# A transformer block on Trainium2: all 33 feed-forward weight halves cast in chunks 0 and 1, and stored as bf16 in chunk 1

## The chip, the cores and the metric

The kernel runs on the 8 cores of one Trainium2 chip. Each core has its own batch element and does all of its work; nothing is exchanged. The metric is the device time of the slowest core in microseconds (us).

## The reference

One residual block, for x of 8 x 4096 x 1024 in float32. What matters here is the order of the parts and, for the change, the last two lines, whose weights are 1024 x 5632 and 2816 x 1024:

```python
h = _rmsnorm(x, g_mix)
bc, cc, vc, q, k, va, gc_pre, ga_pre = split(h @ w_in)
y_c = _short_conv_mixer(bc, cc, vc, conv_w) @ w_conv_out
y_a = _diff_attention(q, k, va, ...) @ w_attn_out        # block-causal, 4 heads x 2
x = x + (sigmoid(gc_pre + b) * y_c + sigmoid(ga_pre + b) * y_a) @ w_o
gt, up = split(_rmsnorm(x, g_ffn) @ w_gate_up)
x = x + (silu(gt) * up) @ w_down
```

## The kernel before

**Tiling.** A core's 4096 positions go in 8 chunks of 512 (T). The weights come as 61 "halves" of 128 x 2048 float32 (1 MB) in the DRAM tensor `wblk`; on chip a half is bf16 (0.5 MB) and lies in one of the 7 slots of `wS` (NW = 7). Halves 28 to 49 are gate and up (one half has the eight gate and the eight up tiles of one feed-forward column block), 50 to 60 are down, packed so that a half serves one or two of the eight output blocks.

**Order of the work.** One list, `tb.order`, sets the order on every engine: each engine's program walks it and emits what is its own. The kinds that matter: K, V, Q, CV (input projections, lines 693 to 713), S and P (attention, lines 764 and 781), GC, GA, CO, AO, WO (gates, branch outputs, output projection), G and U (gate and up, line 746), D0, D1, D2 (down, line 753, three pieces per output block). Projections of chunk j+2, the down stage of chunk j and the attention of chunk j+1 are woven into each other, so a "stage" below is a stretch of the time axis: chunk 0's gate/up stage runs from about 261 to 353 us, its down stage from 368 to 451; chunk 1's from 516 to 613 and from 631 to 706.

**Weights: cast, store, load.** A half's first use in a chunk makes a load number n; the slots are given out in order to whichever came free first, which for most of the feed-forward means that load n takes the slot of load n-7. There are two ways for a half to arrive. A *cast* (line 646, issued by POOL on queue q0) reads the float32 half from `wblk` and writes bf16 into the slot. A *load* (line 592, issued by SP on q1) reads the bf16 half from the scratch tensor `wsc`. A *store* (line 582, SP, q1) writes the slot to `wsc`; SP issues it at the half's first use in the list, once the cast has landed. Which of the three happen is set in `Tables.__init__`:

```python
self.cast.append(hf not in stored and hf not in MAIN)
if self.cast[n]:
    ...
    if hf not in LATE or hf in passed:
        stored.add(hf)
        ...
    passed.add(hf)
```

So a half that is not LATE is cast and stored in chunk 0 and loaded from chunk 1 on. A LATE half is cast in chunk 0 without a store, cast again and stored in chunk 1, and loaded from chunk 2 on. MAIN halves (0 to 11) are kept in other tiles for chunks 0 and 1 and have code of their own.

**Waits.** Before a slot is written again, POOL (cast) or SP (load) waits for the last matmul that reads the old half, and, if the old half was stored, for that store to have landed. Both engines run in order, so what stands behind such a wait waits too. POOL also does the seven additions per chunk for the second norm (line 658). SP also has the x tiles (line 604, `xs`; each waits until ACT has normalised the tile before, line 823), the residual tiles (line 626, `xr`), the spill of the first residual (line 629) and the outputs (line 633). There are three `xr` tiles (NXR = 3); after an output SP waits until it has landed before it fills that tile again:

```python
else:
    done = sum(1 for m in range(n - NXR + 1) if m % NXR == slot and tb.xkey[m][0] == "D")
    sp.wait_ge("xo%d" % slot, 16 * done)
```

Of the kernel before, what the change touches and what calls it, by code (L numbers as in the profile page):

```python
# [26 lines left out]
H_AO, H_WO, H_GU, H_DN, NH = 22, 24, 28, 50, 61  # L27
# [11 lines left out]

NW = 7  # L40
MAIN = [H_K, H_K + 1, H_Q, H_Q + 1, H_V, H_V + 1] + [H_CONV + n for n in range(6)]
LATE = [h for h in range(H_GU, NH) if h % 2 == 1]
NXR = 3
XAT = 9
VW = 130
# [289 lines left out]
class Tables:  # L335


    def __init__(self):
# [56 lines left out]
        for n, (hf, r) in enumerate(self.loads):  # L395
            slot = self.slot[n]
            self.cast.append(hf not in stored and hf not in MAIN)
            if self.cast[n]:
                casts[slot] += 1
                self.landed.append(("c%d" % slot, 16 * casts[slot]))  # L400
                if hf not in LATE or hf in passed:
                    stored.add(hf)
# [851 lines left out]
```

## Time and profile before

| | us |
|---|---|
| median of 3 runs | 2311.08 |
| lowest, highest of the 3 | 2309.65, 2671.97 |
| the profiled execution's own time | 2312.49 |
| its span on the slowest core | 2311.4 |
| spans of the eight cores | 2301.3 to 2311.4 |

The profile shows one execution on its slowest core. Busy times are of engines: PE is TensorE, DVE VectorE, ACT ScalarE, POOL GpSimd, SP SyncE. The DMA share is the mean busy share of the core's 16 DMA engines. In `wS<-wblk` the name on the left is written and that on the right is read; sizes are those of the bf16 side. "To landing" is the time from the issue of a DMA to its completion. A wait is put down to what ended it.

### The profile page before, as it was taken

To read this page: it belongs to the slowest core of one execution; us is meant where nothing else is said; L and a number is where in the kernel's file an instruction comes from. 1 tells how busy PE (TensorE), PEld (TensorE's weight loads), DVE (VectorE), ACT (ScalarE), POOL (GpSimd) and SP (SyncE) were. 2 spreads that over 40 slices of the span, in tenths; PEclk is the share of its full clock that TensorE was granted. 3 is DMA by queue.
4 is the path that set the end of the run, shared out by engine and by line. 5 is a ranking of instruction groups with operands and counts; after the bars stand their busy time and mean duration, and the time that the engine had idled before them with its cause. 6 is when DMAs were issued, how large, how long until landed. Compare 5 with 4: busy or idle time off the path is not lost.

```text
span 2311.4 us, 47568 instructions; the slowest of 8 cores (2301.3 to 2311.4 us)
## 1 busy us (share of the span) xinstructions
PE 2181.1 (94%) x16719; PEld 1153.8 (50%) x17024; DVE 1071.7 (46%) x2453; ACT 1044.2 (45%) x1761; POOL 113.1 (5%) x140
## 2 busy tenths in 40 slices
PE   5878899899999999999999999999999999999899
PEld 2434445455454555555554555555555545555344
DVE  6775545544455544535446344453444353222332
ACT  3543443145433554355543555535565446664110
POOL 1001110010001000010000100001000001000100
PEclk9989999999999999999999999999999999999899
DMA  9764998778576534564345543445333454224644
GB/s 188 162 208 115 226 206 188 215 204 196 168 219 206 171 128 130 192 192 140 118 142 171 183 137 111 137 158 183 120 119 107 138 171 136 83 89 148 208 159 151
DMA packets 120840, 371.15 MB, mean 161 GB/s; under 512 B 13344, under 2 KB 14240, under 8 KB 120480
## 3 DMA queue, kind: packets, MB, share of 16 engines
q1 hardware_dynamic: 109264, 327.70, 43.6%
q0 software_dynamic: 11344, 40.38, 11.1%
q8 instruction: 143, 2.34, 0.4%
q14 instruction: 89, 0.73, 0.1%
HBM read 341.81 MB, written 66.58 MB: 177 GB/s over the span
## 4 chain that ended last, share of the span: by engine, by line
PE 78%; DVE 6%; DMA 6%; issue 5%; ACT 4%; SPq 1%; DVEq 0%; ACTq 0%; POOL 0%; POOLq 0%
PE bank L746 22%; PE bank L713 15%; PE bank L753 11%; PE ob L781 10%; PE sc L764 6%; PE bank L699 6%; PE bank L730 3%; PE bank L718 2%; PE bank L724 2%; DMA out<-xr 2%; DMA wsc<-wS 1%; ACT Pb L890 1%; DMA xr<-xT 1%; ACT oS L902 1%; DMA big<-x 1%
## 5 line engine op out<-in xcount | busy, mean ns | idle before, releaser
L746 PE MATMUL bank<-h,wS 128*128 128x512 bf16 x2696 | 633.7, 381 | 18.1 <-DVE big L1149 5.7
L890 ACT ACTIVATE Pb<-sc 128x768 bf16<-128x768 f32 (+3 forms) x576 | 519.5, 950 | 193.0 <-PE sc L764 191.9
L746 PEld LDWEIGHTS bank<-h,wS 128*128 128x128 bf16 x2816 | 266.3, 98 | 293.1 <-issue 19.7
L713 PE MATMUL bank<-h,wS 128*128 128x512 bf16 x1551 | 371.7, 384 | 10.5 <-DMA wS<-wsc 5.3
L781 PE MATMUL ob<-Vs,Pb 128*128 128x129 bf16 x4224 | 333.6, 221 | 8.4 <-ACT oS L898 8.1
L753 PE MATMUL bank<-big,wS 128*128 128x512 bf16 x1350 | 319.0, 381 | 4.3 <-ACT scrU L849 0.8
L781 PEld LDWEIGHTS ob<-Vs,Pb 128*128 128x128 bf16 x4224 | 261.3, 98 | 103.7 <-issue 17.6
L1141 DVE SCALAR_TENSOR_TENSOR scrM<-scrM,bank 128x512 f32<-128x512 f32 x176 | 120.9, 687 | 305.1 <-ACT scrM L883 304.8
L713 PEld LDWEIGHTS bank<-h,wS 128*128 128x128 bf16 x1600 | 152.7, 99 | 188.3 <-issue 24.5
L883 ACT ACTIVATE scrM<-bank 128x512 f32<-128x512 f32 x176 | 104.8, 595 | 268.0 <-PE bank L746 267.0
L753 PEld LDWEIGHTS bank<-big,wS 128*128 128x128 bf16 x1408 | 133.8, 98 | 144.4 <-issue 6.7
L764 PE MATMUL sc<-qT,kT 64*128 64x128 bf16 x4224 | 170.1, 217 | 13.0 <-ACT Pb L890 9.9
L764 PEld LDWEIGHTS sc<-qT,kT 64*128 64x128 bf16 x4224 | 119.3, 94 | 124.8 <-issue 121.1
L1149 DVE TENSOR_TENSOR big<-bank,scrM 128x512 bf16<-128x512 f32 x176 | 121.7, 692 | 128.7 <-PE bank L746 118.5
L658 POOL TENSOR_TENSOR scrM<-scrM 128x512 f32<-128x512 f32 x56 | 71.0, 1268 | 1554.9 <-ACT scrM L870 1554.2
L1154 DVE SCALAR_TENSOR_TENSOR xr<-bank,xr 128x512 f32<-128x512 f32 x64 | 44.2, 691 | 213.7 <-PE bank L753 213.2
L699 PE MATMUL bank<-wS,h 128*128 128x512 bf16 x553 | 131.3, 381 | 1.2
L730 PE MATMUL bank<-mixT,wS 128*128 128x512 bf16 x491 | 116.1, 383 | 5.9 <-DVE mixT L1120 2.5
L863 ACT ACTIVATE scrM<-bank,small 128x512 f32<-128x512 f32 x64 | 44.0, 687 | 169.5 <-PE bank L713 163.7
L1128 DVE SCALAR_TENSOR_TENSOR big<-bank,xr 128x512 f32<-128x512 f32 x56 | 38.7, 692 | 127.3 <-PE bank L730 94.9
L1054 DVE TENSOR_TENSOR scrZ<-bank,tabs 128x512 f32<-128x512 f32 x64 | 44.2, 690 | 107.0 <-ACT scrM L830 106.7
L898 ACT COPY oS<-ob 128x258 f32<-128x258 f32 x128 | 48.0, 375 | 87.3 <-PE ob L781 86.9
(135 smaller groups left out, 1728.9 us busy)
## 6 DMA issues: line engine op xcount, KB each, us to landing
wS<-wsc SPq DMA_DIRECT2D x400, 512.0 KB, 3.9
wS<-wblk POOLq DMA_DIRECT2D x65, 512.0 KB, 8.8
wsc<-wS SPq DMA_DIRECT2D x49, 512.0 KB, 9.3
xr<-xT SPq DMA_DIRECT2D x64, 256.0 KB, 4.7
xr<-x1s SPq DMA_DIRECT2D x64, 256.0 KB, 3.9
out<-xr SPq DMA_DIRECT2D x64, 256.0 KB, 3.7
x1s<-big SPq DMA_DIRECT2D x56, 256.0 KB, 5.2
xs<-x SPq DMA_DIRECT2D x26, 512.0 KB, 5.0
```

The lines of the kernel that those rows point to most:

```text
L658: nc.gpsimd.tensor_tensor(out=scrM[:, 0, :], in0=scrM[:, 0, :], in1=scrM[:, 1 + i % 2, :], op=ALU.add).then_inc(sm["xa"], 1)
L699: ins = nc.tensor.matmul(bank(*key)[:], lhsT=h1[:, j % 2, k, i * 128:(i + 1) * 128], rhs=w512(b0 + k // 4, j, k % 4), start=(k == 0), stop ...
L713: ins = nc.tensor.matmul(bank(*key)[:], lhsT=w_(hf, j, o + k), rhs=h1[:, j % 2, k, :], start=(k == 0), stop=(k == 7))
L730: ins = nc.tensor.matmul(bank(*key)[:], lhsT=w_(H_WO + i // 2, j, (i % 2) * 8 + k), rhs=mixT[:, k, :], start=(k == 0), stop=(k == 7))
L746: ins = nc.tensor.matmul(bank(*key)[:], lhsT=w_(H_GU + i, j, o + k), rhs=h2[:, k, :], start=(k == 0), stop=(k == 7))
L753: ins = nc.tensor.matmul(bank("D", j, i)[:], lhsT=w_(H_DN + m // 16, turn(kind, j, i), m % 16), rhs=big[:, k, :], start=(k == 0), stop=(k ...
L764: ins = nc.tensor.matmul(sc[k % 2][:, n, m * 128:(m + 1) * 128], lhsT=kT[n * 64:(n + 1) * 64, h, kt * 128:(kt + 1) * 128], rhs=qT[n * 64:( ...
L781: ins = nc.tensor.matmul(ob[:, n * 129:(n + 1) * 129], lhsT=Pb[:, i % 4, n, m * 128:(m + 1) * 128], rhs=Vs[:, kt, h, 0:129], start=(is_fir ...
L883: nc.scalar.activation(out=scrM[:, i % 3, :], in_=bank(*key)[:], func=AF.Tanh, scale=0.5).then_inc(sm["tf"], 1)
L890: nc.scalar.activation(out=Pb[:, k % 4, :, 0:w], in_=sc[k % 2][:, :, 0:w], func=AF.Exp, scale=0.125).then_inc(sm["ex"], 1)
L1141: nc.vector.scalar_tensor_tensor(out=scrM[:, i % 3, :], in0=scrM[:, i % 3, :], scalar=1.0, in1=bank(*key)[:], op0=ALU.add, op1=ALU.mult).t ...
L1149: nc.vector.tensor_tensor(out=big[:, i, :], in0=bank(*key)[:], in1=scrM[:, i % 3, :], op=ALU.mult).then_inc(sm["bg"], 1)
```

## The change

One line: which halves are LATE. Before, the 16 odd ones of 28 to 60; after, all 33.

```diff
-LATE = [h for h in range(H_GU, NH) if h % 2 == 1]
+LATE = list(range(H_GU, NH))
```

The 17 even halves (28, 30, ... 60) are therefore not stored in chunk 0, and in chunk 1 they are cast and stored where they were loaded. The number of stores stays 49; casts into `wS` go from 65 to 82, loads from `wsc` from 400 to 383. PE, DVE and ACT keep their instructions and their order.

POOL from the end of chunk 0's output projection to the end of its list, before and after (L658 are the additions, L646 the casts; x32 are those of chunk 0's feed-forward):

```order
 L658 TENSOR_TENSOR scrM<-scrM 128x512 x2
 L646 DMA wS<-wblk 128x2048 x32
-L658 TENSOR_TENSOR scrM<-scrM 128x512 x7
-L646 DMA wS<-wblk 128x2048 x16
+L658 TENSOR_TENSOR scrM<-scrM 128x512 x5
+L646 DMA wS<-wblk 128x2048
+L658 TENSOR_TENSOR scrM<-scrM 128x512 x2
+L646 DMA wS<-wblk 128x2048 x32
 L658 TENSOR_TENSOR scrM<-scrM 128x512 x42
```

In chunk 1 the run of 16 casts has become 33, the first of which stands ahead of the last two additions.

SP in chunk 1's gate/up stage, before (L604 is an x tile, L582 a store, L592 a load):

```order
L604 DMA xs<-x 128x1024
L592 DMA wS<-wsc 128x2048
L582 DMA wsc<-wS 128x2048
L592 DMA wS<-wsc 128x2048
L582 DMA wsc<-wS 128x2048
L592 DMA wS<-wsc 128x2048
L604 DMA xs<-x 128x1024
L582 DMA wsc<-wS 128x2048
L592 DMA wS<-wsc 128x2048
L582 DMA wsc<-wS 128x2048
L592 DMA wS<-wsc 128x2048
L604 DMA xs<-x 128x1024
```

The same stretch after:

```order
L604 DMA xs<-x 128x1024
L582 DMA wsc<-wS 128x2048 x4
L604 DMA xs<-x 128x1024
L582 DMA wsc<-wS 128x2048 x5
L604 DMA xs<-x 128x1024
L582 DMA wsc<-wS 128x2048 x5
L604 DMA xs<-x 128x1024
L582 DMA wsc<-wS 128x2048 x2
L592 DMA wS<-wsc 128x2048
```

Between two x tiles there were stores and loads in turn; there are now runs of four and five stores and no load.

## Rows read from the trace of the kernel before

**Rows 1.** The page: span, and busy time of each engine

```profile
span 2311.4 us, 47568 instructions; the slowest of 8 cores (2301.3 to 2311.4 us)
...
PE 2181.1 (94%) x16719; PEld 1153.8 (50%) x17024; DVE 1071.7 (46%) x2453; ACT 1044.2 (45%) x1761; POOL 113.1 (5%) x140
```

**Rows 2.** The page, 40 slices: DMA share, tenths

```profile
DMA  9764998778576534564345543445333454224644
```

**Rows 3.** Windows: length, each engine's busy us, PEclk, DMA share, GB/s

```profile
238.00:349.00 111.00, 105.20 (x665) 52.26 (x677) 58.12 (x147) 47.81 (x92) 14.78 (x25) 0.98 1.01 205
368.00:440.00 72.00, 66.29 (x386) 32.44 (x393) 36.36 (x93) 17.26 (x42) 4.51 (x9) 0.95 0.86 211
497.00:608.00 111.00, 106.31 (x766) 55.24 (x777) 56.30 (x142) 52.54 (x95) 6.09 (x12) 0.98 0.76 190
613.00:631.00 18.00, 17.95 (x127) 9.07 (x127) 10.12 (x21) 8.88 (x16) 0.08 (x1) 1.00 0.33 79
631.00:703.00 72.00, 71.27 (x473) 36.32 (x480) 37.62 (x96) 21.67 (x49) 2.04 (x4) 1.00 0.77 222
```

**Rows 4.** Timeline, chunk 0 down stage, SP and the waiting PE instruction

```profile
375.08 0.34 SPq L633 DMA_DIRECT2D out<-xr  x1
...
416.12 0.39 SPq L633 DMA_DIRECT2D out<-xr  x1
423.55 0.32 SPq L626 DMA_DIRECT2D xr<-x1s  x1
424.03 0.32 SPq L592 DMA_DIRECT2D wS<-wsc  x1
...
445.82 0.38 SPq L633 DMA_DIRECT2D out<-xr  x1
...
429.10 1.44 PE L713 MATMUL bank<-h,wS 128*128 128x512 bf16 x3 [5.29 <-DMA wS<-wsc]
```

**Rows 5.** Waits of PE, 238 to 349 us, the longest in total

```profile
PE bank L746 <- DVE big L1149: 1.2, 2, 0.9
```

**Rows 6.** DMA queues and issues, and POOL's wait for stores, 238 to 349 us

```profile
q0 software_dynamic: 3244, 11.85, 69.3%
q1 hardware_dynamic: 3386, 10.72, 30.8%
...
wS<-wblk POOLq DMA_DIRECT2D x23, 512.0 KB, 11.7
...
POOL wS L646 <- DMA wsc<-wS: 32.2, 5, 14.3
```

**Rows 7.** DMA queues and issues, 497 to 608 us

```profile
q1 hardware_dynamic: 4338, 15.22, 39.7%
...
wS<-wblk POOLq DMA_DIRECT2D x11, 512.0 KB, 7.2
```

**Rows 8.** DMA issues, 368 to 440 us: the outputs

```profile
out<-xr SPq DMA_DIRECT2D x7, 256.0 KB, 7.9
```

**Rows 9.** DMA queues, issues, 631 to 703 us; first and last output

```profile
q0 software_dynamic: 576, 2.10, 16.6%
...
out<-xr SPq DMA_DIRECT2D x8, 256.0 KB, 5.8
...
637.52 0.34 SPq L633 DMA_DIRECT2D out<-xr  x1
...
700.94 0.34 SPq L633 DMA_DIRECT2D out<-xr  x1
```

**Rows 10.** Timeline of POOL, two of chunk 1's casts

```profile
520.13 0.53 POOL L646 DMA_DIRECT2D wS<-wblk  x1 [6.14 <-PE bank L746]
...
579.49 0.53 POOL L646 DMA_DIRECT2D wS<-wblk  x1 [7.97 <-PE bank L746]
```

**Rows 11.** Timeline of SP, the x tiles in chunk 1's gate/up stage

```profile
532.69 0.33 SPq L604 DMA_DIRECT2D xs<-x  x1
...
557.30 0.33 SPq L604 DMA_DIRECT2D xs<-x  x1
```

## The prediction

> **What bounds the kernel now.** I read the span and the busy shares first [rows 1]: TensorE (PE) is busy 94% of 2311.4 us, no other engine much over 50%. A change that touches only DMAs can therefore give or take only what PE spends waiting for them. The slices come next [rows 2]: the DMA engines are at nine tenths or more in the first slices, where the weights are cast, and at three to five tenths later. So the places to read are the feed-forward stages of chunks 0 and 1, the only ones where line 646 casts. I cut them by the windows [rows 3]. Chunk 0's gate/up stage (238 to 349 us) has DMA at 1.01, chunk 1's (497 to 608) at 0.76. Chunk 0's down stage (368 to 440) has 0.86 and only 66.29 us of PE in 72; chunk 1's (631 to 703) 0.77 and 71.27 of 72. The waits of PE in chunk 0's down stage name the cause: 5.3 us, once, for a weight load [rows 4]. In chunk 0's gate/up stage no DMA is among PE's waits, although the DMA engines never rest there; the largest is 1.2 us [rows 5]. What the reader is to see: a full DMA queue alone costs PE nothing, because the weights are asked for seven halves ahead; a late answer costs.
>
> **What the change does.** LATE goes from the 16 odd halves of 28 to 60 to all 33. The 17 even ones lose their store in chunk 0, and in chunk 1 each is cast again (POOL, line 646) where it was loaded as bf16 (SP, line 592), and stored then (line 582). From chunk 2 on nothing changes. PE, DVE and ACT have the same instructions in the same order.
>
> **Prices.** In the window 238 to 349 queue q0 moved 11.85 MB, 22.6 halves of 0.524 MB, in 69.3% of 111 us [rows 6]: 76.9 us, so a cast takes 3.40 us of all 16 engines. In 497 to 608 q1 moved 15.22 MB in 39.7% of 111 us [rows 7]: 44.1 us for 29 halves, 1.52 us each, load or store alike. A cast in place of a load is 1.88 us dearer, and the store comes on top: 3.40 us more per even half in chunk 1, 57.8 us for 17, against 17 x 1.52 = 25.8 us taken from chunk 0. Neither is a time of the kernel until PE waits for it.
>
> **Chunk 0, gate/up.** The 11 even halves of this stage lose 11 x 1.52 = 16.7 us of DMA, so 1.01 x 111 falls from 112 to 95 us (0.86). PE waits for no DMA there today, so the gain is 0. POOL's waits for stores go too (32.2 us in 5 [rows 6]); they delay casts, and casts arrive in time now.
>
> **Chunk 0, down.** Six stores go: 0.86 x 72 = 62 us becomes 53 (0.73), which is under chunk 1's 0.77 of today, a stage without a stall. How the stall arises: SP runs in order, and after each of the eight D2 results it sends the output and then holds until it has landed before it reloads the xr tile. One such hold is 423.55 - 416.12 = 7.4 us, and behind it stood the weight load issued at 424.03 for which PE began only at 429.10 [rows 4]. The outputs take 7.9 us to land in chunk 0 [rows 8] and 5.8 us in chunk 1 [rows 9]. The eight outputs go out from 375.08 to 445.82, 70.7 us, in chunk 0, and from 637.52 to 700.94, 63.4 us, in chunk 1, which has the more attention work between them [rows 4, 9]. I take the difference, 7.3 us, as the price of the congestion (it has the 5.3 us, and the clock below full behind them: 0.95 in the window [rows 3]). Gain: 7 us, with bounds 0 (the stall is due to the casts, which stay) and 9.
>
> **Chunk 1, gate/up.** The 111 us from 497 to 608 hold 11 casts now and would hold 22.6: 76.9 us. The q1 work stays at 44.1, since even halves' loads become stores. Sum 121 us of DMA in 111 us, 10 us over. Does PE see it? Cast of half i is issued when half i-7 is done, six halves before its use. The pace of a half is (579.49 - 520.13) / 14 = 4.24 us (those two casts were released by U 0 and U 14) [rows 10], so the lead is 25.4 us. A cast under a full queue took 11.7 us to land [rows 6]; with the 10 us of backlog at the end of the stage 21.7, still inside the lead. What eats lead is the store: a slot is cast into again only once its store has landed, and in the new order SP issues the stores in runs of 4, 5, 5 behind the x tiles, which it sends 25 us apart (532.69, 557.30) [rows 11]. A run of five stores shares the engines with the casts, so its last lands about 2 x 5 x 1.52 = 15 us after 532.69 and 557.30; that half's own use ends at about the same time (U 8 near 554, the stores done near 548 to 551). Late reissues of 3 to 8 us for the first of a run come out, each inside the lead. I take 2 us, with bounds 0 (as chunk 0 at 1.01 shows) and 21 (no lead left: 22 halves at 3.40 + 1.52 + 0.28 for the x tiles = 5.20 us each, less the 4.24 of today). Then 613 to 631 is a stretch at 0.33 of DMA [rows 3], in which the backlog drains.
>
> The Trainium skill (HBM Reference, Specifications) puts a core's effective share at 358 GB/s when both cores of a pair stream. By that page, as an estimate, a half that is cast (1.05 MB read) and stored (0.52 MB written) needs 4.4 us, and with the x tiles the stage would be about 9 us over without a lead, instead of 21. The rows' 3.40 + 1.52 us are dearer, and the measurement decides; no run here shows the share itself.
>
> **Chunk 1, down.** Four casts moved 2.10 MB in this window [rows 9]; five more are issued in it: 5 x 3.40 = 17 us on 0.77 x 72 = 55.4, so 72.4 us of DMA in 72. The two stages of today give a scale: 0.77 costs nothing, 0.86 costs 7.3 us, so 81 us per unit of share. SP's holds point the same way. If the stage grows by s, the share is 72.4/(72+s), and s = 81 x (72.4/(72+s) - 0.77) gives s = 9.5. Bounds: 0 (the loads that PE needs now have less in q1's way in front of them: stores are issued as soon as their cast has landed) and 19 (81 x 0.24, no relief by growth). I take 10. SP has a new wait here as well: a store is issued in order once its cast has landed, with outputs and loads behind it; where a cast is late PE waits for the same cast anyway, so I add nothing.
>
> The Trainium skill (DMA: Bandwidth & Descriptors, Queues, rings and completion order) says that each engine takes turns between the queues that have work, a packet at a time. By that rule outputs and loads on q1 would not stand behind the whole backlog of casts in q0, and the growth stays nearer to 0 than to 19. The trace agrees in part: outputs landed in 7.9 us in chunk 0 against 5.8, not in tens of us.
>
> **Queues moved past.** One cast of chunk 1 now stands between the fifth and sixth of the seven additions on POOL (line 658). The sums behind it are waited for by XS, but the cast is released by WO 5, which ends before the square that the next addition needs: 0.
>
> **Sum.** -7 + 2 + 10 = +5 us on the profiled execution, whose own time is 2312.5 us (span 2311.4); the median of the runs shown is 2311.1, 1.4 below. Predicted: 2317 us, 0.2% over, and its own range 2308 to 2330.
>
> **Rivals.**
> B, hidden: chunk 1's stages absorb the casts by their lead, as chunk 0's gate/up stage does at 1.01. For it: that stage. Against: the down stage of chunk 0 stalled already at 0.86. Time: 2312.5 - 7 = 2305 us.
> C, the slots serialize (slower): in chunk 1 each slot goes cast, use, store, cast, and nothing in the lead is left, so the gate/up stage runs at 5.20 us a half and the down stage grows without relief: 21 + 19 - 7 = +33, 2346 us. For it: POOL already waited up to 14.3 us for one store with every second half stored [rows 6]. Against: it needs store wait and landing together over 25.4 us. It decides from the point at which casts land after the U before their use. With all of the 57.8 us on the path and no gain in chunk 0 the end would be 2370, its tail.
> D, nothing: chunk 0's stall comes from the casts and stays, chunk 1 absorbs: 2312.
>
> **Chances.** Forecast 0.48, B 0.20, C 0.20, D 0.12. A measurement of this kernel can tell about 2% (46 us: under 2265, over 2357) from no change. Nothing here reaches the lower bound, as the largest gain is 9 us: 0.01. Over the upper one lies only C's tail: 0.05. Within 2%: 0.94. The range 2303 to 2342 holds the forecast, B, D and the nearer half of C.
>
> **What would show it.** Right: chunk 0's outputs spaced as chunk 1's today (about 63 us over eight) and no PE wait for a weight load there; DMA at about 0.86 and 0.73 in chunk 0's two stages and near 1.0 in both of chunk 1's; outputs landing in over 7.9 us in chunk 1's down stage, with one or two PE waits of 3 to 8 us for a load or cast there, and none in the gate/up stages; chunks 2 to 7 unchanged. Wrong: PE waits for wblk casts in chunk 1's gate/up stage (C); no wait in chunk 1's down stage (B); chunk 0's stall still there (D).

## The result and the profile after

The changed kernel takes 1.0065 times as long as before, 95% interval 1.0041 to 1.0089: about 15 us more (9.5 to 20.6). The profiled execution took 2326.39 us, against 2312.49 before. (Some executions of either kernel, with one die at a lower clock, are up to some 360 us longer; they are left out of this ratio and of all below, which leaves two executions of the changed kernel.) The forecast was 2317, inside a range of 2303 to 2342. So the direction and the class (no change by 2%) came out, and the size was three times the forecast 5 us.

The table below is the main reading of this study: for each core the first matmul of line 753 (down) and the end of the last one in chunks 0, 1 and 2, from the timeline of PE, and the mean of the eight cores. What lies behind chunk 2's down stage is 1.8 us shorter after, and with it the stretches add up to the mean span of the cores, 2305.4 and 2317.1 us.

| us, mean of 8 cores | before | after | difference |
|---|---|---|---|
| start of chunk 0's down stage | 368.8 | 369.1 | +0.3 |
| chunk 0's down stage | 72.4 | 64.0 | -8.4 |
| from there to chunk 1's down stage (its gate/up stage lies in it) | 189.9 | 199.6 | +9.7 |
| chunk 1's down stage | 67.1 | 78.4 | +11.3 |
| from there to chunk 2's down stage | 199.9 | 200.5 | +0.6 |
| chunk 2's down stage | 70.3 | 70.3 | 0 |

The page of the changed kernel, and its windows, the same stretches as in [rows 3]:

```profile
span 2325.3 us, 47872 instructions; the slowest of 8 cores (2307.8 to 2325.3 us)
...
PE 2202.1 (95%) x17024; PEld 1153.5 (50%) x17024; DVE 1071.6 (46%) x2453; ACT 1043.8 (45%) x1761; POOL 122.0 (5%) x157
...
DMA  9765977799887643564435633356333444224654
```

```profile
238.00:349.00 111.00, 105.86 (x673) 51.90 (x673) 58.26 (x147) 49.40 (x94) 15.26 (x26) 0.98 0.88 165
368.00:440.00 72.00, 70.28 (x423) 34.38 (x421) 39.62 (x99) 17.84 (x43) 4.76 (x9) 1.00 0.88 190
497.00:608.00 111.00, 106.93 (x786) 55.11 (x785) 57.10 (x136) 52.63 (x96) 10.04 (x19) 1.00 1.00 214
613.00:631.00 18.00, 12.70 (x77) 6.01 (x78) 4.60 (x11) 5.35 (x9) 1.07 (x2) 0.81 0.85 190
631.00:703.00 72.00, 65.28 (x442) 32.63 (x441) 32.05 (x81) 21.34 (x47) 4.75 (x9) 0.95 0.88 208
```

Chunk 0's gate/up stage went from 1.01 to 0.88 of DMA and PE's busy time did not move. Its down stage gave PE 4 us of busy time back, at a DMA share that is no lower than before (0.88 against 0.86). (About 1 us of the 4 is no gain: the trace of the kernel before has 16719 of 17024 matmul records, 386 against 393 weight loads in this window, so its PE time is a little understated, on the page as in the windows.) In chunk 1's gate/up stage DMA is at 1.00 and PE still works as before; the loss comes behind it, between 613 and 631, where PE was busy 17.95 of 18 us and is busy 12.70 now, and in the down stage.

PE's waits there, from its timeline (what ended each is in brackets):

```profile
618.30 5.23 PE L699 MATMUL bank<-wS,h 128*128 128x512 bf16 x16 [8.38 <-DMA wS<-wsc]
...
677.14 3.57 PE L713 MATMUL bank<-h,wS 128*128 128x512 bf16 x8 [3.55 <-DMA wS<-wsc]
702.48 2.58 PE L713 MATMUL bank<-h,wS 128*128 128x512 bf16 x8 [3.17 <-DMA wS<-wsc]
709.68 3.61 PE L753 MATMUL bank<-big,wS 128*128 128x512 bf16 x16 [1.69 <-DMA wS<-wblk]
```

Three of four waits are for loads, not for casts. The longest, 8.38 us, is for V's weights; the other seven cores have it too, 6.5 to 8.9 us. Why that load is late stands in SP's timeline. L604 is an x tile, L582 a store, L592 a load:

```profile
572.61 0.33 SPq L604 DMA_DIRECT2D xs<-x  x1
573.03 0.86 SPq L582 DMA_DIRECT2D wsc<-wS  x2
593.93 0.32 SPq L592 DMA_DIRECT2D wS<-wsc  x1
594.34 1.01 SPq L582 DMA_DIRECT2D wsc<-wS  x1
602.61 0.32 SPq L592 DMA_DIRECT2D wS<-wsc  x1
603.02 0.38 SPq L582 DMA_DIRECT2D wsc<-wS  x1
608.03 0.32 SPq L592 DMA_DIRECT2D wS<-wsc  x1
608.44 0.62 SPq L582 DMA_DIRECT2D wsc<-wS  x1
613.22 0.32 SPq L592 DMA_DIRECT2D wS<-wsc  x1
```

The loads at 602.61, 608.03 and 613.22 each come 5 to 8 us behind the store ahead of them: the load goes into the slot of the half that this very store saves, so SP stands until it has landed. Only then is the next store issued, though its half has long been in the slot. The load at 593.93 waits in the same way, 20 us behind the second store of the pair at 573.03. These four are the weights of K and V, two halves each. Before, every second half had no store, and the loads left SP in pairs:

```profile
590.88 0.80 SPq L592 DMA_DIRECT2D wS<-wsc  x2
591.76 0.38 SPq L582 DMA_DIRECT2D wsc<-wS  x1
599.76 1.98 SPq L592 DMA_DIRECT2D wS<-wsc  x2
```

The first of the four loads leaves SP 3 us later than before (593.93 against 590.88), the fourth almost 12 us later (613.22 against 601.4). Each hold is as long as a store takes to land, and that has grown too: in the window 497 to 608 a store landed in 15.9 us (median), against 7.4 before. Behind the wait PE also runs at a lower granted clock for a while, 0.71 from 618.3 to 624.0 us (1.00 is 2.4 GHz, so this is a mix of its two levels, 1.2 and 2.4).

POOL's next casts wait as well. Between 497 and 640 a store ended 81.0 us of its idle time; of the longest piece, 30.1 us before a cast of the down stage went out at 620.10, 20.6 lie behind the last matmul on the old half (598.96) and are the store's own:

```profile
POOL wS L646 <- DMA wsc<-wS: 81.0, 10, 30.1
```

```profile
589.45 0.53 POOL L646 DMA_DIRECT2D wS<-wblk  x1 [9.64 <-DMA wsc<-wS]
620.10 0.54 POOL L646 DMA_DIRECT2D wS<-wblk  x1 [30.12 <-DMA wsc<-wS]
```

The outputs of the two down stages (first and last of eight, to compare with [rows 4, 9]) are 61.5 us apart in chunk 0 and 82.7 in chunk 1:

```profile
375.93 0.34 SPq L633 DMA_DIRECT2D out<-xr  x1
...
437.41 0.56 SPq L633 DMA_DIRECT2D out<-xr  x1
...
640.88 0.34 SPq L633 DMA_DIRECT2D out<-xr  x1
...
723.55 0.37 SPq L633 DMA_DIRECT2D out<-xr  x1
```

### The profile page after: what moved, and what is told of

It reads as the page before. It is cut to its first block, busy times and chain, and to the rows that moved or that the text cites. A ratio compares the mean times of both kernels' runs of the same rounds, so it can differ in the third digit from the quotient of the medians.

```text
span 2325.3 us, 47872 instructions; the slowest of 8 cores (2307.8 to 2325.3 us)
## 1 busy us (share of the span) xinstructions
PE 2202.1 (95%) x17024; PEld 1153.5 (50%) x17024; DVE 1071.6 (46%) x2453; ACT 1043.8 (45%) x1761; POOL 122.0 (5%) x157
## 4 chain that ended last, share of the span: by engine, by line
PE 76%; DMA 9%; DVE 5%; issue 4%; ACT 4%; SPq 1%; DVEq 0%; ACTq 0%; POOL 0%; POOLq 0%
PE bank L746 21%; PE bank L713 15%; PE ob L781 10%; PE bank L753 10%; PE bank L699 6%; PE sc L764 5%; PE bank L730 3%; DMA out<-xr 3%; DMA wsc<-wS 3%; PE bank L718 2%; PE bank L724 2%; ACT Pb L890 1%; DMA xr<-xT 1%; ACT oS L902 1%; DMA big<-x 1%
## 5 line engine op out<-in xcount | busy, mean ns | idle before, releaser
L746 PE MATMUL bank<-h,wS 128*128 128x512 bf16 x2816 | 650.2, 380 | 11.3 <-DVE big L1149 5.7
L713 PE MATMUL bank<-h,wS 128*128 128x512 bf16 x1600 | 379.3, 385 | 10.8 <-DMA wS<-wsc 8.4
L753 PE MATMUL bank<-big,wS 128*128 128x512 bf16 x1408 | 324.5, 379 | 3.3 <-DMA wS<-wblk 1.7
L753 PEld LDWEIGHTS bank<-big,wS 128*128 128x128 bf16 x1408 | 132.9, 98 | 144.4 <-issue 5.1
L764 PE MATMUL sc<-qT,kT 64*128 64x128 bf16 x4224 | 170.4, 218 | 13.6 <-ACT Pb L890 10.4
L658 POOL TENSOR_TENSOR scrM<-scrM 128x512 f32<-128x512 f32 x56 | 71.0, 1267 | 1534.4 <-ACT scrM L870 1533.4
L699 PE MATMUL bank<-wS,h 128*128 128x512 bf16 x576 | 137.5, 387 | 8.4 <-DMA wS<-wsc 8.4
L699 PEld LDWEIGHTS bank<-wS,h 128*128 128x128 bf16 x576 | 55.2, 100 | 67.3 <-issue 14.0
```

Source lines behind the costliest of these rows:

```text
L658: nc.gpsimd.tensor_tensor(out=scrM[:, 0, :], in0=scrM[:, 0, :], in1=scrM[:, 1 + i % 2, :], op=ALU.add).then_inc(sm["xa"], 1)
L699: ins = nc.tensor.matmul(bank(*key)[:], lhsT=h1[:, j % 2, k, i * 128:(i + 1) * 128], rhs=w512(b0 + k // 4, j, k % 4), start=(k == 0), stop ...
L713: ins = nc.tensor.matmul(bank(*key)[:], lhsT=w_(hf, j, o + k), rhs=h1[:, j % 2, k, :], start=(k == 0), stop=(k == 7))
L746: ins = nc.tensor.matmul(bank(*key)[:], lhsT=w_(H_GU + i, j, o + k), rhs=h2[:, k, :], start=(k == 0), stop=(k == 7))
L753: ins = nc.tensor.matmul(bank("D", j, i)[:], lhsT=w_(H_DN + m // 16, turn(kind, j, i), m % 16), rhs=big[:, k, :], start=(k == 0), stop=(k ...
L764: ins = nc.tensor.matmul(sc[k % 2][:, n, m * 128:(m + 1) * 128], lhsT=kT[n * 64:(n + 1) * 64, h, kt * 128:(kt + 1) * 128], rhs=qT[n * 64:( ...
```

## The experiments

Two theories after the result. **B**, bandwidth: chunk 1 loses because 17 casts add more DMA work than fits. **S**, SP's order: chunk 1 loses because 17 more stores stand in SP's list behind the x tiles and ahead of the loads into the same slots, and because slots come free only when they have landed. All runs were timed in five rounds against the kernel before. The stretches are those of the table above, each from one execution of the kernel; casts and stores are counts in the stage, gate/up then down.

| kernel | ratio to before (95%) | down 0 | to down 1 | down 1 | chunk 1 casts | chunk 1 stores |
|---|---|---|---|---|---|---|
| before | 1 | 72.4 | 189.9 | 67.1 | 11, 5 | 11, 5 |
| after | 1.0065 (1.0041 to 1.0089) | 64.0 | 199.6 | 78.4 | 22, 11 | 22, 11 |
| no_store0 | 0.9961 (0.9946 to 0.9976) | 63.9 | 189.5 | 67.1 | 11, 5 | 11, 5 |
| casts_only | 1.0014 (1.0004 to 1.0025) | 71.6 | 187.2 | 71.5 | 22, 11 | 11, 5 |
| stores_also | 1.0054 (1.0033 to 1.0074) | 73.0 | 199.3 | 69.3 | 11, 5 | 22, 11 |
| gu_all | 1.0055 (1.0028 to 1.0082) | 72.8 | 200.8 | 67.6 | 22, 5 | 22, 5 |
| dn_all | 1.0017 (1.0006 to 1.0028) | 63.8 | 189.1 | 77.5 | 11, 11 | 11, 11 |
| act_after | 1.0021 (1.0005 to 1.0038) | 64.1 | 194.1 | 78.0 | 22, 11 | 22, 11 |
| act_all_after | 1.0016 (1.0006 to 1.0026) | 63.7 | 195.1 | 73.2 | 22, 11 | 22, 11 |
| act_before | 1.0017 (1.0002 to 1.0033) | 72.3 | 192.5 | 67.2 | 11, 5 | 11, 5 |
| late_none | 1.0088 (1.0073 to 1.0104) | 79.5 | 187.6 | 67.1 | none | none |
| third | 0.9951 (0.9933 to 0.9969) | 63.8 | 187.0 | 71.4 | 22, 11 | 11, 5 |
| all_third | 0.9986 (0.9976 to 0.9997) | 63.6 | 187.1 | 67.1 | 22, 11 | none |
| stagger | 0.9956 (0.9943 to 0.9970) | 63.8 | 187.2 | 67.2 | 22, 11 | none |

**The gain alone (no_store0).** The even halves are never stored, and chunks 1 to 7 load other halves of the scratch tensor in their place, as many bytes but not the right weights:

```diff
-                if hf not in LATE or hf in passed:
+                if hf >= H_GU and hf not in LATE:
+                    stored.add(hf)
+                elif hf not in LATE or hf in passed:
```
```diff
                         hf = tb.loads[n][0]
+                        if hf >= H_GU and hf not in LATE:
+                            hf = H_GC + (hf - H_GU) // 2 % 12
                         sp.wait_ge(*tb.store_of[hf])
```

> The gain alone. The kernel before, but the 17 even feed-forward halves are never stored; from chunk 1 on they are loaded from other halves of the scratch tensor (same bytes, other weights, so chunks 1 to 7 compute with wrong feed-forward weights; the work on every engine and the number of loads are those of before). What falls away against before is only the 17 stores of chunk 0. If the stores cause chunk 0's stall in the down stage: 8 to 12 us faster than before (the eight outputs of chunk 0 closer together by as much), 2302. If the casts cause it (rival D): within 2 us of before.

Measured 0.9961, 9.0 us faster. Chunk 0's down stage is 8.5 us shorter, and of the other stretches in the table none moves. The stage keeps its casts, so rival D is out. That the six stores of this stage make the gain, and not the eleven of the gate/up stage before it, is shown by the pair dn_all and gu_all below (63.8 and 72.8 us).

**The casts alone (casts_only).**

```diff
-            self.cast.append(hf not in stored and hf not in MAIN)
+            again = r == 1 and hf >= H_GU and hf not in LATE
+            self.cast.append(again or (hf not in stored and hf not in MAIN))
...
-                if hf not in LATE or hf in passed:
+                if not again and (hf not in LATE or hf in passed):
```

> The extra casts alone. The kernel before with its 17 stores in chunk 0 kept, but in chunk 1 the even halves are cast again instead of loaded, and not stored. Theory B (the DMA time of the casts is what chunk 1 loses, 17 x 1.88 us more DMA work): 12 to 25 us slower than before, with PE waiting for loads in chunk 1's down stage. Theory S (the new time comes from the extra stores, which stand in SP's order behind the x tiles and directly ahead of loads into the same slot): 0 to 5 us slower than before.

Measured 1.0014, 3.2 us slower. Theory B falls on the gate/up stage: with 22 casts DMA was at 0.98 there and PE at 109.22 of 111 us (106.31 before, some 107.8 with the missing records), and the stretch to chunk 1's down stage was 2.7 us shorter. The window of casts_only:

```profile
497.00:608.00 111.00, 109.22 (x796) 56.50 (x794) 56.97 (x144) 56.43 (x102) 19.61 (x29) 1.00 0.98 216
```

Its SP timeline at the end of the stage (line numbers are one higher in this kernel: L593 is a load, L583 a store) has the four loads in two pairs, with one hold for a store between them instead of three, and PE waited for none:

```profile
602.71 0.99 SPq L593 DMA_DIRECT2D wS<-wsc  x2
604.10 0.32 SPq L583 DMA_DIRECT2D wsc<-wS  x1
610.89 0.98 SPq L593 DMA_DIRECT2D wS<-wsc  x2
```

The down stage was 4.4 us longer: there 11 casts beside five stores do cost something.

**The stores alone (stores_also).** In chunk 1 the even halves are loaded as before and stored once more:

```diff
             else:
+                if hf not in MAIN:
+                    self.need[n] = self.store_of[hf]
+                if r == 1 and hf >= H_GU:
+                    stores[slot] += 1
+                    self.stored[n] = stores[slot]
+                    self.store_of[hf] = ("s%d" % slot, 16 * stores[slot])
                 loaded[slot] += 1
```
```diff
-                        sp.wait_ge(*tb.store_of[hf])
+                        sp.wait_ge(*tb.need.get(n, tb.store_of[hf]))
```

> The extra stores alone. The kernel before, but in chunk 1 the 17 even halves, loaded as before, are stored once more (the same bytes; their stores in chunk 0 stay). Theory S: most of the loss of the changed kernel in chunk 1 without one more cast: +6 to +10 us up to chunk 1's down stage, where each load of K's and V's weights now waits for the store just ahead of it, and +4 to +8 us in that down stage; 2322 to 2332. Theory B: 17 stores are 26 us of DMA work at 1.52 us, against 32 us for the casts in place of loads, which cost 3 us: 0 to 4 us slower.

Measured 1.0054, 12.5 us slower, 9.4 us of it ahead of chunk 1's down stage, at a DMA share of 0.81: not one more cast, and the changed kernel's loss of that stretch (9.7) is there. In the down stage it lost 2.2 us, less than the 4 to 8 I had expected. And the way to the 9.4 us is another than I had written. The x tile is the victim: SP, held by stores, issued it at 596.98; ACT had waited 9.1 us for it when it could square it, and PE 8.4 us behind (the releaser it names, DVE, was itself behind ACT). SP, ACT and PE of stores_also (line numbers are seven higher in this kernel: L599 is a load, L611 an x tile, L753 gate and up):

```profile
596.57 0.32 SPq L599 DMA_DIRECT2D wS<-wsc  x1
596.98 1.80 SPq L611 DMA_DIRECT2D xs<-x  x1
...
605.92 1.06 ACT L824 ACTIVATE byT<-xs 128x1024 bf16<-128x1024 f32 x1 [9.14 <-DMA xs<-x]
...
610.63 5.39 PE L753 MATMUL bank<-h,wS 128*128 128x512 bf16 x15 [8.40 <-DVE onT L1187]
```

So the place at which SP's lateness reaches PE depends on what is queued behind the stores: V's load in the changed kernel, an x tile here. Common to both is that SP stands for the landing of every store that has a load into its slot behind it.

**Gate/up alone and down alone (gu_all, dn_all).**

```diff
-LATE = [h for h in range(H_GU, NH) if h % 2 == 1]
+LATE = [h for h in range(H_GU, NH) if h < H_DN or h % 2 == 1]
```
```diff
-LATE = [h for h in range(H_GU, NH) if h % 2 == 1]
+LATE = [h for h in range(H_GU, NH) if h >= H_DN or h % 2 == 1]
```

> The change for the gate and up halves alone (28 to 49 all LATE, of the down halves the odd ones as before). Theory S: PE's wait of about 8 us for a load of V's weights at the end of chunk 1's gate/up stage stays, because it is made by store and load in turn on SP; of the gain in chunk 0's down stage little, since its six stores stay: 5 to 12 us slower than before, 2317 to 2324. Theory B: 11 of 17 casts and their share of the loss, about 8 us slower, but with the loss spread over chunk 1's down stage and no wait at the V loads.

> The change for the down halves alone (50 to 60 all LATE, of gate and up the odd ones as before). Chunk 0's down stage loses its six stores: most of the gain, 6 to 10 us. Chunk 1's down stage gets six casts and six stores: it loses 5 to 10 us. Theory S and B both: within 4 us of before, 2308 to 2316; under S the wait for V's weights at 613 us is absent, and under B PE waits in the down stage as it does with the whole change.

gu_all: 1.0055, 12.7 us slower, with +10.9 us ahead of chunk 1's down stage, the V-load wait (6.1 us on the slowest core), and both down stages as before. dn_all: 1.0017, 3.9 us slower: -8.6 in chunk 0's down stage, +10.4 in chunk 1's, nothing between. The two parts of the change work in different stages and add up to it within their intervals: 12.7 + 3.9 = 16.6 against 15.

**The same stores from another engine (act_after, act_before, act_all_after).** ACT issues the stores of gate and up halves behind its wait for the gate matmuls; SP skips them. act_after is the changed kernel with this edit, act_before the kernel before with it; act_all_after does the same for the stores of the down halves too, at D0, D1 and D2 in ACT's list.

```diff
-                    if n in tb.stored:
+                    if n in tb.stored and kind != "G":
...
                     ac.wait_ge("pe_d", done)
+                    for n in tb.first_at.get(key, []):
+                        if n in tb.stored:
+                            ac.wait_ge(*tb.landed[n])
+                            nc.scalar.dma_start(out=wsc_d[tb.loads[n][0]].rearrange("p (k c) -> p k c", k=4), in_=wS[:, tb.slot[n]]).then_inc(
+                                sm["s%d" % tb.slot[n]], 16)
```

> The changed kernel, but the stores of gate and up halves are issued by ACT, right behind its wait for the gate matmuls of that half (no new wait; the half has landed by then), instead of by SP behind the x tiles and between the loads. Every DMA of the changed kernel is still made. Theory S (order on SP): the 10 us that the changed kernel loses between chunk 0's and chunk 1's down stages go, the down stages stay as in the changed kernel: 2313 to 2318. Theory B (too much DMA work in the gate/up stage): the loss stays, 2324 to 2328.

> Control: the same move of the gate and up stores to ACT in the kernel before. Theory S: little is lost there today, so 0 to 4 us faster than before, and nothing in the down stages. If ACT pays for issuing the stores (11 in each of chunks 0 and 1), some us slower.

> The changed kernel with the stores of gate, up and down halves issued by ACT (those of the down halves at the place in ACT's list where the half is first used, once it has landed). Asks what the 11 us in chunk 1's down stage are. If SP's order makes them (stores between outputs, holds and loads): that stage falls from 78 us to about 71.5, what the casts alone gave, and the whole to 2308 to 2314. If it is the DMA work of casts and stores together, or the landing of the outputs: it stays at 76 to 79 us, and the whole at 2317 to 2321 as with the gate and up stores alone on ACT.

act_after: 1.0021, so by the ratios 10 us of the changed kernel's 15 are gone with every DMA kept; the profiled stretch to chunk 1's down stage, where I had expected all of them, fell by 5.5 us (199.6 to 194.1), while DMA stayed at 1.00:

```profile
497.00:608.00 111.00, 104.42 (x756) 53.63 (x755) 57.04 (x138) 51.16 (x93) 10.04 (x19) 1.00 1.00 226
```

The V-load wait shrank to 4.2 us on the slowest core and did not go, and PE's busy time in the window is 104.42 us, 2.5 less than in the changed kernel, so something is lost there that SP's order does not explain. For the V load the trace shows what: it still waits for the store in its slot, and stores issued by ACT took 13.9 us to land (median, 497 to 608; 7.1 in act_before). The load that PE waited for went out at 610.28, when a store of 595.25 had landed. The landing time is where the casts come in: 8.4 us with 22 stores and 11 casts (stores_also), 9.5 with 11 stores and 22 casts (casts_only), 15.9 with 22 of each. act_before, the control, was 1.0017, 4 us slower where I expected 0 to 4 faster, with 2.6 us more in the same stretch; what ACT loses by issuing is not settled. Against this control twice the casts and stores cost 1.6 us in the stretch (194.1 to 192.5), against 9.7 when SP issues them; the single cores of act_before lie between 188.7 and 196.9, so this 1.6 is little more than zero within its scatter. act_all_after brought the down stage from 78.0 to 73.2 us (expected 71.5 for SP's order alone, 76 or more without it): about 5 of its 11 us are SP's order, as far as that shows without a run of the kernel before with the same move. The total moved only by 1 us, inside the intervals.

**All stores in chunk 0 (late_none).**

```diff
-LATE = [h for h in range(H_GU, NH) if h % 2 == 1]
+LATE = []
```

> The other end: no half is LATE, all 33 feed-forward halves are stored in chunk 0 and loaded from chunk 1 on (16 casts fewer than before in all). By the additive reading of the stages: chunk 1's down stage 64 to 66 us instead of 67 and nothing gained before it, chunk 0's down stage 8 to 11 us longer than before with five more stores, and 5 to 10 us more in or just behind chunk 0's gate/up stage, where SP has 22 stores behind x tiles and ahead of the loads for K and V: 2322 to 2330. If fewer casts decide: no slower than before.

Measured 1.0088, 20 us slower and worse than the changed kernel, with 16 casts fewer than before. The table shows the down stage at 79.5 us (+7.1); and it starts at 386.1 instead of 368.8, 17.3 us later, where I had expected 5 to 10. PE's waits in the stretch have both forms seen above, 8.45 us behind an x tile and 4.39 for V's load:

```profile
345.06 7.78 PE L746 MATMUL bank<-h,wS 128*128 128x512 bf16 x24 [8.45 <-DVE big L1149]
372.04 6.21 PE L699 MATMUL bank<-wS,h 128*128 128x512 bf16 x16 [4.39 <-DMA wS<-wsc]
```

**Candidates (third, all_third, stagger).** All change, in the kernel before, the one condition that says in which chunk r a half is stored; in this order:

```diff
-                if hf not in LATE or hf in passed:
+                if r >= (0 if hf < H_GU else 1 if hf in LATE else 2):
```
```diff
-                if hf not in LATE or hf in passed:
+                if r >= (0 if hf < H_GU else 2):
```
```diff
-                if hf not in LATE or hf in passed:
+                if r >= (0 if hf < H_GU else 2 if hf in LATE else 3):
```

> A candidate. The even halves are cast in chunks 0, 1 and 2 and stored in chunk 2, the odd ones as before. Chunk 0 loses its 17 stores (9 us faster, as without these stores), chunk 1 gets casts without stores (3 us slower, as with the casts alone), and chunk 2, whose DMA share is 0.4 to 0.5, gets casts and stores. Theory S: chunk 2 loses where SP has store and load in turn, 2 to 8 us, for 2306 to 2314. If chunk 2's low DMA share decides: 0 to 2 us there, 2305 to 2308, and faster than before.

> A candidate: all 33 halves are cast in chunks 0, 1 and 2 and stored in chunk 2. Against the candidate before it (even halves so, odd ones stored in chunk 1) chunk 1 loses its 16 stores and chunk 2 gets 16 more. Chunk 1's down stage goes from 71 to 68 to 70 us (11 casts, no store). Chunk 2 has 33 casts and 33 stores, as chunk 1 of the changed kernel, at 9 us more attention work per stage: if SP's order alone counts it loses 10 us or more, 2308 to 2315; if its idle DMA time absorbs them, 0 to 3 us and 2299 to 2303.

> A candidate: odd halves cast in chunks 0 to 2 and stored in chunk 2, even ones cast in chunks 0 to 3 and stored in chunk 3. No chunk stores more than 17 halves and none in chunks 0 and 1. Chunk 1 as in the candidate with all 33 stored in chunk 2; chunks 2 and 3 lose nothing, as chunk 2 lost nothing with 17 casts and stores: 2298 to 2303, 0.4 to 0.6% faster than before. If 33 casts in chunk 2 cost what 33 casts and stores cost in chunk 1's down stage, 2305 to 2312.

third is 0.9951, 11 us faster than before, more than either expectation, and 1.1% faster than the changed kernel: chunk 0 has no feed-forward stores (-8.6), chunk 1 gets only casts added (-2.9 and +4.3), and chunk 2 takes casts and stores at no cost (its down stage is 70.3 us, as before). all_third (0.9986, 3 us faster than before) shows the cleanest row: with 11 casts and no store chunk 1's down stage is 67.1 us, not a tenth of a microsecond over the one with 5 casts and 5 stores. Its chunk 2, with 11 and 11, is 78.4 us, the same 78.4 as chunk 1 of the changed kernel (the gate/up stretch before it lost only 0.5 us, 200.4 against 199.9). The window and the outputs of all_third in chunk 1's down stage:

```profile
619.00:687.00 68.00, 67.75 (x471) 34.49 (x469) 33.85 (x89) 22.80 (x50) 4.75 (x9) 1.00 0.74 177
```
```profile
out<-xr SPq DMA_DIRECT2D x7, 256.0 KB, 6.0
```

stagger is 0.9956; its chunk 1 is as good, its chunk 2 has 72.0 us (+1.7) in the down stage. third and stagger are not told apart by their intervals.

## Why the prediction was right or wrong

- **Prices.** A cast was put at 3.40 us of all engines, a store or load at 1.52. After: 62.9% of 111 us for 10.91 MB, 20.8 halves, is 3.36 us; 36.7% for 12.65 MB is 1.69 us a half, a tenth more than forecast. Held near enough; that a store costs what a load does is not borne out: stores alone on ACT's queue (act_after, 24.3% of 111 us for 10.54 MB) took 1.34 us each.
- **Chunk 0, gate/up:** gain 0. Held; the down stage starts at 369.1 instead of 368.8. The share forecast (0.86) was 0.88.
- **Chunk 0, down:** -7, measured -8.4 (no_store0: -8.5). The sum held; the route by DMA share did not. I had forecast a share of 0.73 and no wait; the share is 0.88, above the 0.86 that stalled, with 1.7 us of PE waiting for a load instead of 5.3 and a granted clock of 1.00 in the window instead of 0.95:

```profile
PE bank L713 <- DMA wS<-wsc: 1.7, 1, 1.7
```

  The share of busy DMA engines is not what makes this stage late.
- **Chunk 1, gate/up:** +2, measured +9.7 for the stretch to the down stage. This is the step that failed, at the sentence that 613 to 631 is a stretch in which the backlog drains. I had followed the casts against their lead, which held (no PE wait for a cast there), and not the loads for K and V, which SP issues at the end of the same stage: each of the four waits for the store just ahead of it and holds SP for its landing, where before only two did, and PE waited 8.38 us for the fourth. Between 613 and 631, DMA was at 0.85 where I had it drain from 0.33. The order printed ahead of the prediction stopped just short of that place; its next rows have store and load in turn. Three runs show that the stores in SP's list make the loss: casts alone, none; stores alone, the same loss, though by way of an x tile; stores from ACT, over half of it gone in the profile. Casts add to it by making the stores land later, which SP waits for; how many of the 9.7 us that is, no run separates.
- **Chunk 1, down:** +10, measured +11.3. Right in size for a reason that is wrong, so by luck: the scale of 81 us per unit of share asks for some 9 us at 0.88, and the changed kernel's chunk 0 runs its down stage at 0.88 in 64.0 us, 8.4 less than at 0.86. Casts and stores together make it: 11 and 5 cost 4.4, 5 and 11 cost 2.2, 11 and 11 cost 11.3 (10.4 in dn_all), 11 and 0 nothing. I had also written that outputs would land in over 7.9 us; they landed in 7.3 (631 to 725).
- **POOL's addition moved past a cast:** 0. Held as far as the table shows.
- **Chunks 2 to 7:** unchanged. Held (+0.6 and 0 for chunk 2, -1.8 for all that follows, where casts_only and stores_also, equal to the kernel before in these chunks, are 1.0 and 1.5 us shorter too).
- **Rivals.** B in its strict form was wrong, but casts are hidden, as it said. D fell with chunk 0's down stage. C named the slot's chain of cast, use, store, cast, and for it spoke POOL's idle time ended by stores, which went to 81 us in ten (such a piece counts from the last cast on, so it holds more than the store's wait); its price, 33 us, assumed that nothing of the lead would be left, and PE waited for no cast in the gate/up stage.

The Trainium skill's page DMA: Bandwidth & Descriptors (Queues, rings and completion order) has each engine taking turns between the queues that have work. What casts_only shows is in line with it: q0 was busy 64.9% of the window and the three loads on q1 landed in 6.4 us, against 5.7 in the same window before. Yet q1 is not free of delay: in the changed kernel, with q0 at 62.9%, the stores that SP sent on q1 in runs landed in 15.9 us.

```profile
q0 software_dynamic: 3168, 11.54, 64.9%
...
wS<-wsc SPq DMA_DIRECT2D x3, 512.0 KB, 6.4
```

**What stays open.** The start of chunk 0's down stage, ahead of which most kernels of the table differ only by stores, lay between 367.9 and 373.8 us (late_none apart), with no order by the number of stores: casts_only and stores_also, which do in chunk 0 just what the kernel before does, started at 373.8 and 370.3 against its 368.8. A few us of each total can be that scatter. Beyond this: what makes the 6 us of the down stage's 11 that are left once SP issues no store (73.2 us, against 67.1 with 11 casts and no store at all); why stores issued by ACT cost the kernel before 4 us; and why chunk 2's gate/up stage bears 22 stores nearly free where chunk 1's does not (more attention work to hide them, 200 against 190 us, is only argued).

## What to carry to other kernels

A queue that is full by its busy share need not cost anything, and a store whose data nobody reads for a long time can: look at what stands behind it in the issuing engine's order, and at which buffers come free only when it has landed. Price an added DMA by that list to its very end, loads of the next stage included, and not by bandwidth. Where work is done once and read later (here a bf16 copy of the weights), put it in the stage with slack, even if that means repeating a part that is hidden (the cast): with the even halves cast three times and stored in chunk 2, third beat both kernels.

## What the runs showed of the hardware

- 16 DMA engines at 0.98 to 1.01 of busy time for 111 us on end left TensorE untouched (casts_only in chunk 1, the kernel before in chunk 0), with casts asked for some 25 us ahead.
- A cast of a 128x2048 half (1 MB read, 0.5 MB written) took 3.4 us of all 16 engines, a plain transfer of its bf16 form 1.5 to 1.7 on SP's queue, where loads and stores mix, and 1.3 on ACT's with stores alone. That the dearer of the two was nearly free in the gate/up stage and the cheaper one cost 9.4 us was not expected.
- Where casts and stores both doubled, a store took 13.9 us to land instead of 7.1 (act_after, act_before; medians, 497 to 608 us); where one alone doubled it took 8.4 (stores_also) or 9.5 (casts_only).
- A wait named in the profile can be two engines away from its cause: PE's 8.4 us "for DVE" were an x tile that SP had issued late.
